# Moving the softmax sums, the z evacuation and two blocks of matmuls at the boundary between head pairs

## The chip, the cores and the metric

The kernel runs on one core of a Trainium2 chip. The metric is the device time of one execution in microseconds. Engines: PE (TensorE, matmuls; PEld is its weight load), DVE (VectorE), ACT (ScalarE), POOL (GpSimd), SP (SyncE, which only issues DMAs here).

## The reference, cut to what matters

One inference step of a two-layer decoder with 1024 prompt tokens and 8 decode tokens, width 1024, 16 heads of 64. Layer 0 is a gated MLP over chunks of 128 positions. Layer 1, on which the change works, is attention with a forgetting decay, and a SiLU gate z:

```python
def forget_attend(q, c_q, q_pos, k, v, c_k, k_pos):
    logits = jnp.einsum('nqhd,nkhd->nhqk', q, k).astype(jnp.float32) * (FA_HEAD_DIM ** -0.5)
    decay = jnp.swapaxes(c_q, 1, 2)[..., :, None] - jnp.swapaxes(c_k, 1, 2)[..., None, :]
    causal = k_pos[None, :] <= q_pos[:, None]
    logits = jnp.where(causal, logits + decay, -jnp.inf)
    p = jax.nn.softmax(logits, axis=-1)
    return jnp.einsum('nhqk,nkhd->nqhd', p.astype(v.dtype), v)
...
    o = o.reshape(n, s, FA_WIDTH)
    return (o * jax.nn.silu(z)) @ w_out + b_out
```

All values are float32. The kernel gets that precision out of a faster matmul format by splitting each operand into a high and a low part and adding three products (`three`, lines 1546 to 1550).

## The kernel before, in words

The attention part works on pairs of heads, `j` = 0 to 7. `phase(j)` exists once for each engine, and each engine runs its own list in order; semaphores tie them. Phase 0 and phase 7 are written out, phases 1 to 6 are a loop. In `phase(j)` PE interleaves two things: the attention of pair j, and the projections k, v, q, z of pair j+1. The projections are 64 `step`s: `step(j+1, q, n)`, with q the kind (0 k, 1 v, 2 q, 3 z) and n = 0 to 15, of which 8 fill the columns of tokens 0 to 511 (half 0) and 8 those of 512 to 1023 (half 1). A step is three matmuls of 128x512. Step n = 0 of a kind runs first eight small matmuls for the decode samples (`sample_cols`, line 1705). Phase 7 has no steps, as there is no pair 8.

The projections use banks 0 and 1 of PSUM in turn. z, half 0 stands in bank 0 and z, half 1 in bank 1, and the next k writes bank 1 first. So the first step of the next phase waits until z, half 1 has been read:

```python
wait(pe, *((S("zs_done"), 4 * j - 1) if q == 0 else (S("ev_h"), 6 * j + 2 * q)))
```

z is read twice: ACT makes its tanh (`z_tanh`, line 773, into `zth`), then DVE's `z_evac` copies bank to `y2T` (line 1229, this one frees the bank) and multiplies by the tanh (line 1231).

The attention of a pair, in PE's order: `peak(j, 0)` to `peak(j, 7)` compute scores once for the row maxima (DVE line 1288 reduces them to `nmin`); `spread` broadcasts those (ACT line 829 copies them to `mb`); `scores(j, c)`, c = 0 to 11, compute the scores again in chunks, DVE's `exponents(j, c)` (line 1313) adds decay and maximum into `parg`, ACT's `probs` (lines 838 and 840) takes the exponential and its high part `p_hi`, POOL's `p_low` (line 506) the low part `p_lo`; `values(j, c)` (lines 1815 to 1817) multiply by v into banks 6 and 7. Chunks 0 to 3 are query half 0, 4 to 11 are half 1. One side of each bank collects o, the other the softmax sums.

After `values(j, 3)` and `values(j, 11)`: DVE's `gate_o` (lines 1322, 1323) multiplies o by the gate z; ACT's `take_sums` (lines 805, 806) copies the sums to `rc`; DVE's `invert` (line 1331, two halves) inverts them, and `divide_o` (line 1336) multiplies. `rc` and `zth` are one place in SBUF:

```python
rc = at("rc", [P, HALF], F32, const_end[0])
zth = at("zth", [P, HALF], F32, const_end[0])
```

so `take_sums(j, 1)` comes after both halves of z of pair j+1, and `invert(j, 1, ...)` and `divide_o(j, 1)` are run by DVE in phase j+1, between its peaks and exponents.

At the boundary also stand: `kq_high` (ACT line 816) and `kq_low` (DVE line 1248), the high and low parts of k (tile KA) and q (tile QA) of the next pair, each ahead of `peak(j+1, 0)`; `transpose_vt` (PE line 1743), which turns v of the next pair into banks 4 and 5; `v_hi` (ACT line 822) and `v_lo` (DVE line 1237), which copy it to `Vst`. `peak(j+1, 1)` writes banks 4 and 5 again and waits for `v_lo`.

Of the kernel before, what the change touches and what calls it, by code (L numbers as in the profile page):

```python
# [15 lines left out]
F32 = mybir.dt.float32  # L16
# [42 lines left out]
def wait(eng, sem, value):  # L59

    if isinstance(value, int) and value <= 0:
        return
    eng.wait_ge(sem, value)


def settle(eng, sem):

    eng.sem_inc(sem, 1)


def trunk(nc, units, w_ada0, w_ada, c_t, x_t, cols_d, ws_t, bs_row, ln_rows, table, cache_k, cache_v, cache_f,
          y_out, ys_out, k_out, v_out, f_out, kqv_s_out, vn_out):
    ctx = ExitStack()
    with ctx:
        sems = {}

        def S(name):
            if name not in sems:
                sems[name] = ctx.enter_context(nc.semaphore(name))
            return sems[name]  # L80
# [175 lines left out]
        def bank(b):  # L256
            return ps[b // 2][:, b % 2, :]
# [5 lines left out]


        KIND = (0, 2, 1, 3)

        def v_block(part, kt, h):

# [334 lines left out]
        def _(act):  # L603
# [192 lines left out]
                settle(act, S("settled"))  # L796
                A(dst[:, cs], src, ACT.Identity, bias=bias).then_inc(S("ev_h"), 1)

            def take_sums(j, half, more):

                act.wait_ge(S("pv_done"), 24 * j + 8 + 16 * half)
                act.wait_ge(S("zs_done"), 4 * j + 4 if half == 0 or not more else 4 * j + 8)
                wait(act, S("o_step"), 8 * j + 4 * half)
                settle(act, S("settled"))
                A(rc[0:HD, :], bank(6)[HD:P, :], ACT.Copy).then_inc(S("o_sums"), 1)
                A(rc[HD:P, :], bank(7)[0:HD, :], ACT.Copy).then_inc(S("o_sums"), 1)

            def kq_high(j, n):

                tile, src = ((KA, kf), (QA, qf))[n]  # L810
                act.wait_ge(S("ev_h"), 6 * j + 4 * n + 2)
                if n == 0:
                    wait(act, S("s_done"), 24 * j)
                for h in range(2):
                    rows = slice(h * HD, (h + 1) * HD)
                    A(tile[rows, h, :], src[rows, :], ACT.Copy).then_inc(S("kq_hi"), 1)

            def v_hi(j):
                act.wait_ge(S("vt_done"), j + 1)
                wait(act, S("pv_done"), 24 * j)  # L820
                settle(act, S("settled"))
                A(Vst[:, 0, :, 0:3:2, :], pair(2).rearrange("p (t h d) -> p t h d", t=TT, h=2), ACT.Copy).then_inc(S("v_hi"), 1)
# [26 lines left out]
            evac(0, 2, 0)  # L849
            evac(0, 2, 1)  # L850
            split_hi(1, 0)
            kq_high(0, 0)
            z_tanh(0, 0)
            kq_high(0, 1)
            act.wait_ge(S("f_out"), 16)
            v_hi(0)
            z_tanh(0, 1)
# [5 lines left out]
            def phase(j, more):  # L863
                if more:
                    split_hi(j + 1, 1)
                    evac(j + 1, 0, 0)
                shift(j, 0)
                if more:
                    evac(j + 1, 0, 1)
                    split_hi(j + 1, 2)  # L870
                    evac(j + 1, 1, 0)
                probs(j, 0)
                probs(j, 1)
                if more:
                    evac(j + 1, 1, 1)
                probs(j, 2)
                probs(j, 3)
                shift(j, 1)
                probs(j, 4)
                if more:  # L880
                    evac(j + 1, 2, 0)
                take_sums(j, 0, more)
                if more:
                    split_hi(j + 1, 3)
                probs(j, 5)
                probs(j, 6)
                if more:
                    evac(j + 1, 2, 1)
                    split_hi(j + 2, 0)
                for c in range(7, 11):  # L890
                    probs(j, c)
                if more:
                    z_tanh(j + 1, 0)
                probs(j, 11)
                if more:
                    kq_high(j + 1, 0)
                    z_tanh(j + 1, 1)
                    kq_high(j + 1, 1)
                    v_hi(j + 1)
                take_sums(j, 1, more)  # L900

            phase(0, True)
            with act.Fori(1, KB - 1) as j:
# [34 lines left out]
        def _(dve):  # L938
# [282 lines left out]
            def z_evac(j, half):  # L1221

                cs = slice(half * HALF, half * HALF + HALF)
                dve.wait_ge(S("z_th2"), 2 * j + half + 1)
                settle(dve, S("settled"))
                if isinstance(j, int) and j == 0:
                    for t in range(2):
                        dve.wait_ge(S(f"scr_x_out{t}"), 16 * TT // 2)
                v.tensor_scalar(y2T[:, j, cs], bank(half), kqvzS[:, 3, j, 8:9], 0.5, ALU.add, ALU.mult).then_inc(S("zs_done"), 1)  # L1229
                dve.wait_ge(S("zs_done"), 4 * j + 2 * half + 1)  # L1230
                v.scalar_tensor_tensor(y2T[:, j, cs], zth[:, :], 1.0, y2T[:, j, cs], ALU.add, ALU.mult)\
                    .then_inc(S("zs_done"), 1)
# [5 lines left out]
                                Vst[:, 0, :, 0:3:2, :].bitcast(F32), ALU.subtract)\  # L1238
                    .then_inc(S("v_hl"), 1)

            def kq_low(j, n):

                tile, src = ((KA, kf), (QA, qf))[n]
                for h in range(2):
                    rows, other = slice(h * HD, (h + 1) * HD), slice((1 - h) * HD, (2 - h) * HD)
                    dve.wait_ge(S("kq_hi"), 4 * j + 2 * n + h + 1)
                    settle(dve, S("settled"))
                    v.tensor_tensor(tile[other, h, :], src[rows, :], tile[rows, h, :].bitcast(F32), ALU.subtract)\
                        .then_inc(S("kq_lo"), 1)

            def y2_low(k):
                if k == 0:
# [49 lines left out]
            def exponents(j, c):  # L1302
                half, kt, off, slot, diag = chunk(c)
                for h in range(2):
                    r = (2 * c + h) % 4
                    dve.wait_ge(S("s_done"), 24 * j + 2 * c + h + 1)
                    wait(dve, S("pv_done"), 24 * j + 2 * c + h - 3)
                    if c in (0, 4) and h == 0:
                        dve.wait_ge(S("mb_ready"), 2 * j + half + 1)
                    if c == 0 and h == 0:  # L1310
                        dve.wait_ge(S("cph_in"), j + 1)
                    settle(dve, S("settled"))
                    v.scalar_tensor_tensor(parg[:, r, off:HALF], ps[1 + slot][:, h, off:HALF], cph[:, h, kt:kt + 1],  # L1313
                                           mb[:, h, off:HALF], ALU.add, ALU.add).then_inc(S("arg_ready"), 1)
# [10 lines left out]
            def invert(j, half, part):  # L1325

                if part == 0:
                    dve.wait_ge(S("o_sums"), 4 * j + 2 * half + 2)
                    settle(dve, S("settled"))
                ps_ = slice(part * HALF // 2, (part + 1) * HALF // 2)  # L1330
                v.reciprocal(rc[:, ps_], rc[:, ps_]).then_inc(S("o_step"), 1)

            def divide_o(j, half):
                cs = slice(half * HALF, half * HALF + HALF)
                dve.wait_ge(S("o_step"), 8 * j + 4 * half + 3)
                v.tensor_tensor(y2T[:, j, cs], y2T[:, j, cs], rc[:, :], ALU.mult).then_inc(S("o_step"), 1)

            split_lo(0, 1)
            evac_s(0, 0)
# [5 lines left out]
            split_lo(0, 3)  # L1345
            evac_s(0, 3)
            split_lo(1, 0)
            kq_low(0, 0)
            z_evac(0, 0)
            kq_low(0, 1)  # L1350
            v_lo(0)
            z_evac(0, 1)

            def phase(j, more):
                later = not isinstance(j, int) or j > 0
                key_decay(j)
                if more:
                    evac_s(j + 1, 0)
# [6 lines left out]
                peak(j, 2)  # L1365
                peak(j, 3)
                peak_round(j, 0)
                if later:
                    invert(j - 1, 1, 0)
                peak(j, 4)  # L1370
                if more:
                    evac_s(j + 1, 1)
# [10 lines left out]
                    evac_s(j + 1, 2)  # L1383
                else:
                    score(0)
                if later:
                    invert(j - 1, 1, 1)
                exponents(j, 3)
                if later:
                    divide_o(j - 1, 1)  # L1390
                exponents(j, 4)
                gate_o(j, 0)
                exponents(j, 5)
# [25 lines left out]
                    score(5)  # L1419
                exponents(j, 11)  # L1420
                if more:
                    kq_low(j + 1, 0)
                    z_evac(j + 1, 1)
                    kq_low(j + 1, 1)
                gate_o(j, 1)
                if more:
                    v_lo(j + 1)

            phase(0, True)
            with dve.Fori(1, KB - 1) as j:  # L1430
# [112 lines left out]
        def _(pe):  # L1543
# [295 lines left out]
            def phase(j, more):  # L1839

                def steps(a, b):
                    for n in range(a, b):
                        if more:
                            step(j + 1, n // 16, n % 16)
# [22 lines left out]
                scores(j, 0)  # L1867
                steps(27, 29)
                scores(j, 1)
                steps(29, 32)  # L1870
                values(j, 0)
                scores(j, 2)
                steps(32, 33)
                values(j, 1)
                steps(33, 35)
                scores(j, 3)
                steps(35, 37)
                values(j, 2)
# [20 lines left out]
                scores(j, 11)  # L1899
                steps(59, 61)  # L1900
                values(j, 10)
                steps(61, 64)
                values(j, 11)
                if more:
                    transpose_vt(j + 1)

            phase(0, True)
            with pe.Fori(1, KB - 1) as j:
# [165 lines left out]
```

## Time and profile before

| | |
|---|---|
| median of 3 runs | 1958.32 us (1958.12 to 1959.09) |
| profiled execution | 1958.12 us, span 1956.6 us |
| PE busy | 1827.5 us, 93% of the span |
| DVE busy | 921.8 us, 47% |
| ACT busy | 606.2 us, 31% |
| POOL busy | 406.6 us, 21% |
| chain that ended last, by engine | PE 77%, DVE 11%, ACT 5%, issue 4%, POOL 2%, DMA 1% |
| mean granted TensorE clock | 0.961 |

Busy shares are means over stages with different limits. The chain that ended last is followed back from the last instruction to whatever released each one. A time in brackets behind a row of the timeline is idle time of that engine just before it, with what ended it; where there is none, the engine had no idle time of note. Rows of the timeline are start and length in microseconds. Matmuls overlap: a 128x512 matmul is shown with 0.39 us, but the next starts 0.23 us behind it.

### The profile page before, as it was taken

The numbers are of one execution on the slowest core, as the hardware profiler recorded it, in microseconds if no ns is written. First come the engines' busy times: TensorE is split into PE (matmuls) and PEld (weight loads), VectorE is DVE, ScalarE is ACT, GpSimd is POOL, SyncE is SP. The second block draws the span as 40 slices with busy tenths as digits, with TensorE's granted clock in tenths as the row PEclk, the third lists the DMA queues.
The fourth block names the chain that finished last, engine by engine and source line by source line (L and its number), as shares of the span: only waits on it lengthen the run. The fifth ranks groups of instructions, "written<-read, shape, count | busy, mean of one in ns | idle before, by whom it ended". The sixth has DMA issues, their size and how long they took to land.

```text
span 1956.6 us, 27923 instructions
## 1 busy us (share of the span) xinstructions
PE 1827.5 (93%) x10256; PEld 1567.6 (80%) x10256; DVE 921.8 (47%) x1423; ACT 606.2 (31%) x962; POOL 406.6 (21%) x424
## 2 busy tenths in 40 slices
PE   7999989999999989998599999999999998779898
PEld 2899989999999988997577878787877877457643
DVE  1533353333323335112724465665656565689662
ACT  0311121111111125112512545364453546252220
POOL 0000021111101000000510524233342524253120
PEclk9999999999999999999789999999999999689998
DMA  7111021221221212220222120211112121328490
GB/s 304 54 43 43 32 76 55 86 77 51 86 86 50 80 54 76 72 80 22 86 89 65 54 76 33 89 50 64 47 71 66 41 86 49 105 98 305 163 414 37
DMA packets 46589, 172.03 MB, mean 88 GB/s; under 512 B 6122, under 2 KB 6762, under 8 KB 45378
## 3 DMA queue, kind: packets, MB, share of 16 engines
q1 hardware_dynamic: 29202, 111.91, 16.7%
q0 software_dynamic: 17328, 59.33, 8.7%
q8 instruction: 37, 0.61, 0.1%
q14 instruction: 22, 0.18, 0.0%
HBM read 145.68 MB, written 17.15 MB: 83 GB/s over the span
## 4 chain that ended last, share of the span: by engine, by line
PE 77%; DVE 11%; ACT 5%; issue 4%; POOL 2%; DMA 1%; DVEq 0%; ACTq 0%; SPq 0%; POOLq 0%
PE bank L1548 18%; PE bank L1550 17%; PE bank L1549 17%; PE bank L1965 3%; PE bank L1647 3%; PE bank L1705 2%; PE bank L1764 2%; PE bank L1815 2%; PE bank L1557 2%; PE bank L1636 2%; PE bank L1794 1%; POOL p_lo L506 1%; PE bank L1817 1%; PE bank L1816 1%; PE bank L1795 1%
## 5 line engine op out<-in xcount | busy, mean ns | idle before, releaser
L1548 PE MATMUL bank<-h_hi,w_lo 128*128 128x344 f32 x1152 | 373.5, 324 | 5.0 <-DVE h_lo L984 4.3
L1549 PE MATMUL bank<-h_lo,w_hi 128*128 128x344 f32 x1152 | 368.1, 320 | 0.0
L1550 PE MATMUL bank<-h_hi,w_hi 128*128 128x344 f32 x1152 | 367.8, 319 | 0.0
L506 POOL TENSOR_TENSOR p_lo<-parg,p_hi 128x512 fp32r<-128x512 f32 (+1 forms) x192 | 203.7, 1075 | 209.4 <-ACT p_hi L840 206.9
L1548 PEld LDWEIGHTS bank<-h_hi,w_lo 128*128 128x128 f32 x1152 | 217.1, 188 | 11.3 <-issue 8.6
L1548 PE MATMUL bank<-x_hi,w_lo 128*128 128x512 f32 x528 | 221.8, 420 | 1.8 <-DVE y2T L1229 1.2
L1549 PEld LDWEIGHTS bank<-h_lo,w_hi 128*128 128x128 f32 x1152 | 217.1, 188 | 0.0
L1550 PEld LDWEIGHTS bank<-h_hi,w_hi 128*128 128x128 f32 x1152 | 216.9, 188 | 0.0
L1550 PE MATMUL bank<-x_hi,w_hi 128*128 128x512 f32 x528 | 209.7, 397 | 0.0
L1549 PE MATMUL bank<-x_lo,w_hi 128*128 128x512 f32 x528 | 208.7, 395 | 0.0
L1548 PE MATMUL bank<-y_hi,w_lo 128*128 128x344 f32 (+1 forms) x512 | 175.8, 343 | 15.2 <-DVE y_lo L1255 8.0
L1313 DVE SCALAR_TENSOR_TENSOR parg<-bank,cph,mb 128x512 f32<-128x512 f32 (+1 forms) x192 | 109.3, 608 | 157.0 <-PE bank L1797 115.2
L1549 PE MATMUL bank<-y_lo,w_hi 128*128 128x344 f32 (+1 forms) x512 | 173.5, 339 | 0.0
L1550 PE MATMUL bank<-y_hi,w_hi 128*128 128x344 f32 (+1 forms) x512 | 173.2, 338 | 0.0
L838 ACT ACTIVATE parg<-parg 128x512 f32<-128x512 f32 (+1 forms) x192 | 98.9, 515 | 174.7 <-DVE parg L1313 174.7
L950 DVE TENSOR_TENSOR w_lo<-raw,w_hi 128x1024 fp32r<-128x1024 f32 x89 | 118.6, 1333 | 64.3 <-ACT w_hi L610 64.3
L443 POOL TENSOR_TENSOR vcur<-V,vr 128x1024 f32<-128x1024 f32 x16 | 33.0, 2063 | 550.5 <-PE bank L1636 327.8
L1550 PEld LDWEIGHTS bank<-x_hi,w_hi 128*128 128x128 f32 x528 | 100.5, 190 | 22.8
L1548 PEld LDWEIGHTS bank<-y_hi,w_lo 128*128 128x128 f32 x512 | 96.9, 189 | 25.1 <-issue 15.0
L1548 PEld LDWEIGHTS bank<-x_hi,w_lo 128*128 128x128 f32 x528 | 102.5, 194 | 17.9 <-DVE y2T L1229 1.2
L1288 DVE CUSTOM_DVE_ANT_0 bank<-bank,ckb 128x256 f32<-128x256 f32 (+7 forms) x128 | 94.8, 780 | 45.6 <-PE bank L1765 45.3
L610 ACT ACTIVATE w_hi<-raw 128x1024 fp32r<-128x1024 f32 x89 | 94.4, 1061 | 65.9 <-PE bank L1550 60.2
(288 smaller groups left out, 2925.7 us busy)
## 6 DMA issues: line engine op xcount, KB each, us to landing
raw<-units SPq DMA_DIRECT2D x105, 512.0 KB, 3.3
ada_ring<-w_ada SPq DMA_DIRECT2D x32, 512.0 KB, 3.5
pages<-cache_k POOLq DMA_DIRECT2D x32, 512.0 KB, 5.5
pages<-cache_v POOLq DMA_DIRECT2D x32, 512.0 KB, 10.8
ada_first<-w_ada SPq DMA_DIRECT2D x8, 1024.0 KB, 12.0
ckb<-scr_c POOLq DMA_DIRECT2D x16, 512.0 KB, 4.4
KX<-KA SPq DMA_DIRECT2D x32, 256.0 KB, 4.2
xT<-x_t SPq DMA_DIRECT2D x1, 4128.0 KB, 28.0
```

Of the source, the lines that this page charges most:

```text
L506: g.tensor_tensor(p_lo[:, r, off:HALF], parg[:, r, off:HALF], p_hi[:, r, off:HALF].bitcast(F32), ALU.subtract).then_inc(S("p_ready"), 1)
L610: A(w_hi[:, slot, :, :], raw[:, slot, :, :], ACT.Copy).then_inc(S("hi_ready"), 1)
L838: A(parg[:, r, off:HALF], parg[:, r, off:HALF], ACT.Exp, scale=SCALE).then_inc(S("p_exp"), 1)
L950: v.tensor_tensor(w_lo[:, slot, :, :], raw[:, slot, :, :], w_hi[:, slot, :, :].bitcast(F32), ALU.subtract)\
L1288: v.tensor_tensor_reduce(out=out, in0=out, in1=ckb[:, h, 0:(qt + 1) * P], scale=-1.0, scalar=3e38, op0=ALU.add, op1=ALU.min, accum_out=nmi ...
L1313: v.scalar_tensor_tensor(parg[:, r, off:HALF], ps[1 + slot][:, h, off:HALF], cph[:, h, kt:kt + 1], mb[:, h, off:HALF], ALU.add, ALU.add).t ...
L1548: mm(out, lhs_lo, rhs_hi, start=first, stop=False)
L1549: mm(out, lhs_hi, rhs_lo, start=False, stop=False)
L1550: return mm(out, lhs_hi, rhs_hi, start=False, stop=last)
L1557: last = mm(bank(g)[0:9, :], scT[:, k, :], ada_first[:, g, k, :], start=(k == 0), stop=(k == KB - 1))
L1647: last = mm(bank(4 + a)[0:9, TH:TH + P], scT[:, k, :], ada_ring[:, a, k, :], start=(k == 0), stop=(k == KB - 1))
L1965: last = mm(bank(6 + h), PZ[:, p, b, :], pages[:, s, p, h * 512:(h + 1) * 512], start=(b == 0 and p == 0), stop=False)
```

## The change

Half 1's sums are taken to the first slot of `parg` instead of `rc`. With that, ACT's and DVE's lists at the end of a phase are put in another order, DVE inverts and divides half 1 at the head of the next phase, and PE's list has `values(0)` one step earlier, `values(1)` one step later in the sequence of steps, and `values(11)` and `transpose_vt` ahead of the last two steps. The same operations are run, as many times as before.

```diff
+        def sums(half):
+            return rc[:, :] if half == 0 else parg[:, 0, :]
...
-            def take_sums(j, half, more):
+            def take_sums(j, half):
                 act.wait_ge(S("pv_done"), 24 * j + 8 + 16 * half)
-                act.wait_ge(S("zs_done"), 4 * j + 4 if half == 0 or not more else 4 * j + 8)
-                wait(act, S("o_step"), 8 * j + 4 * half)
+                if half == 0:
+                    act.wait_ge(S("zs_done"), 4 * j + 4)
                 settle(act, S("settled"))
-                A(rc[0:HD, :], bank(6)[HD:P, :], ACT.Copy).then_inc(S("o_sums"), 1)
-                A(rc[HD:P, :], bank(7)[0:HD, :], ACT.Copy).then_inc(S("o_sums"), 1)
+                A(sums(half)[0:HD, :], bank(6)[HD:P, :], ACT.Copy).then_inc(S("o_sums"), 1)
+                A(sums(half)[HD:P, :], bank(7)[0:HD, :], ACT.Copy).then_inc(S("o_sums"), 1)
@@ ACT, before phase 0 (kq_high now does KA and QA) @@
-            kq_high(0, 0)
+            kq_high(0)
             z_tanh(0, 0)
-            kq_high(0, 1)
@@ ACT, end of a phase @@
                 if more:
-                    kq_high(j + 1, 0)
+                    kq_high(j + 1)
+                take_sums(j, 1)
+                if more:
+                    v_hi(j + 1)
                     z_tanh(j + 1, 1)
-                    kq_high(j + 1, 1)
-                    v_hi(j + 1)
-                take_sums(j, 1, more)
@@ DVE, exponents(j, 0) @@
                     if c == 0 and h == 0:
                         dve.wait_ge(S("cph_in"), j + 1)
+                        wait(dve, S("o_step"), 8 * j)
@@ DVE, invert and divide_o @@
-                v.reciprocal(rc[:, ps_], rc[:, ps_]).then_inc(S("o_step"), 1)
+                v.reciprocal(sums(half)[:, ps_], sums(half)[:, ps_]).then_inc(S("o_step"), 1)
...
-                v.tensor_tensor(y2T[:, j, cs], y2T[:, j, cs], rc[:, :], ALU.mult).then_inc(S("o_step"), 1)
+                v.tensor_tensor(y2T[:, j, cs], y2T[:, j, cs], sums(half), ALU.mult).then_inc(S("o_step"), 1)
@@ DVE, before phase 0 @@
-            kq_low(0, 0)
+            kq_low(0)
             z_evac(0, 0)
-            kq_low(0, 1)
@@ DVE, head of a phase @@
-                later = not isinstance(j, int) or j > 0
+                if not isinstance(j, int) or j > 0:
+                    invert(j - 1, 1, 0)
+                    invert(j - 1, 1, 1)
+                    divide_o(j - 1, 1)
                 key_decay(j)
@@ DVE, between peak_round(j, 0) and peak(j, 4) @@
-                if later:
-                    invert(j - 1, 1, 0)
@@ DVE, around exponents(j, 3) @@
-                if later:
-                    invert(j - 1, 1, 1)
                 exponents(j, 3)
-                if later:
-                    divide_o(j - 1, 1)
@@ DVE, end of a phase @@
                 if more:
-                    kq_low(j + 1, 0)
-                    z_evac(j + 1, 1)
-                    kq_low(j + 1, 1)
+                    kq_low(j + 1)
                 gate_o(j, 1)
                 if more:
                     v_lo(j + 1)
+                    z_evac(j + 1, 1)
@@ PE @@
                 scores(j, 1)
-                steps(29, 32)
+                steps(29, 31)
                 values(j, 0)
+                steps(31, 32)
                 scores(j, 2)
-                steps(32, 33)
+                steps(32, 34)
                 values(j, 1)
-                steps(33, 35)
+                steps(34, 35)
                 scores(j, 3)
...
                 values(j, 10)
-                steps(61, 64)
+                steps(61, 62)
                 values(j, 11)
                 if more:
                     transpose_vt(j + 1)
+                steps(62, 64)
```

## Rows read from the trace of the kernel before

**Rows 1.** Windows, one period of the loop; the columns are in its first line.
```profile
core 0: us, PE busy (x) PEld busy (x) DVE busy (x) ACT busy (x) POOL busy (x), PEclk, DMA share, GB/s
...
1388.57:1475.44 86.87, 84.81 (x458) 69.56 (x457) 51.64 (x87) 42.33 (x72) 31.61 (x31) 1.00 0.19 60
```

**Rows 2.** Waits of PE, whole span: us in total, times, longest one.
```profile
PE bank L1764 <- DVE Vst L1237: 8.8, 7, 1.7
```

**Rows 3.** Timeline of PE at a boundary: start, length, line, operation.
```profile
1394.60 0.22 PE L1815 MATMUL bank<-p_hi,Vst 128*128 128x128 f32 x1
...
1396.12 1.85 PE L1705 MATMUL bank<-x1S,raw 128*128 128x9 f32 x16
1397.84 0.50 PE L1548 MATMUL bank<-x_hi,w_lo 128*128 128x512 f32 x1
...
1402.31 0.23 PE L1765 MATMUL bank<-maskb,identb 128*128 128x128 bf16 x1
1403.74 0.39 PE L1764 MATMUL bank<-KA,QA 128*128 128x256 f32 x1 [1.20 <-DVE Vst L1237]
```

**Rows 4.** Timeline of DVE at the same boundary.
```profile
1394.53 2.47 DVE L1248 TENSOR_TENSOR KA<-kf,KA 64x1024 fp32r<-64x1024 f32 x2 [2.15 <-ACT KA L816]
1397.03 0.75 DVE L1229 TENSOR_SCALAR y2T<-bank,kqvzS 128x512 f32 x1
...
1398.54 2.47 DVE L1248 TENSOR_TENSOR QA<-qf,QA 64x1024 fp32r<-64x1024 f32 x2
1401.04 0.68 DVE L1322 TENSOR_TENSOR y2T<-bank,y2T 64x512 f32 x1
...
1402.46 1.23 DVE L1237 TENSOR_TENSOR Vst<-bank,Vst 128x1024 fp32r<-128x1024 f32 x1
...
1407.00 0.57 DVE L1288 CUSTOM_DVE_ANT_0 bank<-bank,ckb 128x384 f32<-128x384 f32 x1 [0.66 <-PE bank L1765]
```

**Rows 5.** Timeline of ACT at the same boundary.
```profile
1395.49 0.69 ACT L773 ACTIVATE zth<-bank,hbz 128x512 f32<-128x512 f32 x1
1396.08 2.12 ACT L816 ACTIVATE QA<-qf 64x1024 fp32r<-64x1024 f32 x2
1398.22 1.03 ACT L822 ACTIVATE Vst<-bank 128x1024 fp32r<-128x1024 f32 x1
1399.27 0.59 ACT L805 ACTIVATE rc<-bank 64x512 f32<-64x512 f32 x1
```

**Rows 6.** Timelines of POOL at the boundary, and of PE in `values(0)`.
```profile
1393.07 1.00 POOL L506 TENSOR_TENSOR p_lo<-parg,p_hi 128x128 fp32r<-128x128 f32 x2 [2.63 <-ACT p_hi L840]
...
1433.28 0.39 PE L1817 MATMUL bank<-p_hi,Vst 128*128 128x512 f32 x1
1434.21 0.50 PE L1815 MATMUL bank<-p_hi,Vst 128*128 128x512 f32 x1 [0.54 <-POOL p_lo L506]
...
1431.89 3.23 POOL L506 TENSOR_TENSOR p_lo<-parg,p_hi 128x512 fp32r<-128x512 f32 x2
```

**Rows 7.** Timeline of DVE in phase 7 and behind it.
```profile
1669.06 1.21 DVE L1261 COPY qtok<-bank 8x1024 f32<-8x1024 f32 x1 [4.69 <-PE bank L1822]
...
1701.80 1.74 DVE L1331 RECIPROCAL rc<-rc 128x256 f32<-128x256 f32 x1
...
1739.27 3.37 DVE L1331 RECIPROCAL rc<-rc 128x256 f32<-128x256 f32 x2
1742.67 0.69 DVE L1336 TENSOR_TENSOR y2T<-y2T,rc 128x512 f32<-128x512 f32 x1
```

**Rows 8.** Timeline of PE before phase 0, and a window (columns as Rows 1).
```profile
1046.42 1.85 PE L1705 MATMUL bank<-x1S,raw 128*128 128x9 f32 x16
1049.42 0.80 PE L1548 MATMUL bank<-x_hi,w_lo 128*128 128x512 f32 x1 [1.16 <-DVE y2T L1229]
...
1052.15 0.45 PE L1548 MATMUL bank<-x_hi,w_lo 128*128 128x512 f32 x1
...
1049.00:1050.00 1.00, 0.58 (x1) 0.50 (x2) 0.97 (x2) 0.00 (x0) 0.00 (x0) 0.50 0.29 90
```

More of the change, by code:

```diff
@@ L797, in evac, with kq_high @@
                 A(dst[:, cs], src, ACT.Identity, bias=bias).then_inc(S("ev_h"), 1)
-            def take_sums(j, half, more):
+            def take_sums(j, half):
                 act.wait_ge(S("pv_done"), 24 * j + 8 + 16 * half)
-                act.wait_ge(S("zs_done"), 4 * j + 4 if half == 0 or not more else 4 * j + 8)
-                wait(act, S("o_step"), 8 * j + 4 * half)
+                if half == 0:
+                    act.wait_ge(S("zs_done"), 4 * j + 4)
                 settle(act, S("settled"))
-                A(rc[0:HD, :], bank(6)[HD:P, :], ACT.Copy).then_inc(S("o_sums"), 1)
-                A(rc[HD:P, :], bank(7)[0:HD, :], ACT.Copy).then_inc(S("o_sums"), 1)
[L808 to L816, printed above, removed]
+                A(sums(half)[0:HD, :], bank(6)[HD:P, :], ACT.Copy).then_inc(S("o_sums"), 1)
+                A(sums(half)[HD:P, :], bank(7)[0:HD, :], ACT.Copy).then_inc(S("o_sums"), 1)
+            def kq_high(j):
+                for n, (tile, src) in enumerate(((KA, kf), (QA, qf))):
+                    act.wait_ge(S("ev_h"), 6 * j + 4 * n + 2)
+                    if n == 0:
+                        wait(act, S("s_done"), 24 * j)
+                    for h in range(2):
+                        rows = slice(h * HD, (h + 1) * HD)
+                        A(tile[rows, h, :], src[rows, :], ACT.Copy).then_inc(S("kq_hi"), 1)
             def v_hi(j):
@@ L881, in phase @@
                     evac(j + 1, 2, 0)
-                take_sums(j, 0, more)
+                take_sums(j, 0)
                 if more:
@@ L1239, in v_lo, with kq_low @@
                     .then_inc(S("v_hl"), 1)
[L1241 to L1249, printed above, removed]
+            def kq_low(j):
+                for n, (tile, src) in enumerate(((KA, kf), (QA, qf))):
+                    for h in range(2):
+                        rows, other = slice(h * HD, (h + 1) * HD), slice((1 - h) * HD, (2 - h) * HD)
+                        dve.wait_ge(S("kq_hi"), 4 * j + 2 * n + h + 1)
+                        settle(dve, S("settled"))
+                        v.tensor_tensor(tile[other, h, :], src[rows, :], tile[rows, h, :].bitcast(F32), ALU.subtract)\
+                            .then_inc(S("kq_lo"), 1)
             def y2_low(k):
```

## The prediction, made before the change was run

> **What bounds the kernel now.** I read the page first: PE is busy 93% of the span and is 77% of the chain that ended last, so what counts is where PE waits. Then the windows: the span holds a loop over head pairs whose period repeats to a hundredth of a microsecond, and in one period of 86.87 us PE is busy 84.81 at the full clock [rows 1]. So the most that any reordering can win is about 2 us a period. Then the waits of PE: `peak` waits 7 times on DVE's `Vst` low part [rows 2], once for each boundary between two phases. Then the timelines of one boundary between two periods, engine by engine.
>
> At the boundary PE runs `values(11)` from 1394.60, transposes v, runs the sample columns from 1396.12 and starts the token steps at 1397.84 [rows 3]. The 1.72 between the last two is no more than the sample columns' own length (shown as 1.85, with the overlap), and no wait is shown. But the wait is close: the first token step writes bank 1 and needs `z_evac(j+1, 1)`, whose first operation ends at 1397.03 + 0.75 = 1397.78 [rows 4]; PE follows it by 0.06. Six steps on, `peak(0)` runs, and `peak(1)` waits for `v_lo`: the last matmul before it starts at 1402.31 and is normally followed within 0.04, but the next starts at 1403.74 [rows 3]. That costs 1.39 us a period. The second loss is in `values(0)`: head 1 could start 0.23 after 1433.28 and starts at 1434.21, when `p_lo` lands: 0.70 [rows 6].
>
> **What the change does, part by part.**
>
> (1) The sums of half 1 go to `parg[:, 0, :]`, so `take_sums(j, 1)` needs no wait for the z of the next pair, and ACT and DVE can be reordered around it. The slot is free then (`pv_done` at 24j+24 covers its last reader), and its next writer, `exponents(j+1, 0)`, comes 25 us later. Cost nothing.
>
> (2) Order of ACT at the boundary. KA, QA, sums, Vst, tanh in place of KA, tanh, QA, Vst, sums. Same instructions: tanh of half 1 moves from 1395.49 to behind QA (2.1), the sums (1.2) and Vst (1.03): it ends near 1400.5, 1.7 before DVE gets to it in (3) [rows 5].
>
> (3) Order of DVE at the boundary. The first operation of `z_evac(j+1, 1)` moves behind three others. KA low still ends at 1397.00 (1394.53 + 2.47). Then QA low 2.50, `gate_o` 1.42 (both from start to start of the next: 1398.54, 1401.04, 1402.46), `v_lo` 1.23: 1402.17; the tanh of (2) is ready before. Then 0.75: 1402.92, and PE can write bank 1 at 1402.98 instead of 1397.84: **5.14 later** [rows 4]. Nothing lets PE go around it: the token step is the next matmul in its order.
>
> (4) PE's own end: `values(11)` is put ahead of steps 62 and 63. Two steps are six matmuls at 0.23, 1.38, so PE arrives at 1394.60 - 1.38 = 1393.22, while `p_lo` of the second head ends only at 1393.07 + 1.00 = 1394.07 [rows 3, 6]: `values(11)` ends near 1394.5 (three matmuls behind that), then transposes (0.9), two steps (1.4) and sample columns (1.7) near 1398.6. The 0.7 lost here is hidden, because PE then waits for (3) until 1402.98 anyway: a new wait of **4.4 us** per boundary.
>
> (5) What that gives back: `v_lo` now ends before PE gets to `peak(1)`, so the 1.39 vanish. Net 5.14 - 1.39 = **3.75** per boundary. Behind 1402.17 DVE has both z operations (1.51, from 1397.03 to 1398.54), then the inversion, 3.37 + 0.69 [rows 7]: 1407.8. What followed `v_lo` before, up to `peak(1)` and a weight split, took from 1403.69 to 1406.34 (1407.00 less the 0.66 idle [rows 4]), 2.65; it now ends near 1410.4. PE's `peak(2)` matmuls come at 1407.00 + 3.75 = 1410.75. So the inversions at the head of the phase are just covered, with 0.3 to spare; uncovered they would cost at most their 4.1. The two places they leave were idle time of DVE in the periodic phases: nothing gained.
>
> Boundaries of this kind: into phases 1 to 6, six: 6 x 3.75 = **+22.5**.
>
> (6) `values(0)` is put one step (0.70) earlier. Its head 1 stays tied to `p_lo` [rows 6], which hangs on `scores(0)` through DVE, ACT and POOL and not on PE's place: it starts at the same 1434.21, but step 31 (0.70) comes after instead of before. `values(1)` did not wait before, so nothing is won by the extra step ahead of it. **+0.70** in each of phases 0 to 6: +4.9. Bounds: -4.9, if `p_lo` came earlier by as much, to +4.9.
>
> (7) The clock. Where PE ran sample columns and then waited (1046.42 to 1049.42, 3.0 us), the granted clock fell to 0.50, that is 1.2 GHz, and the six matmuls from 1049.42 to 1052.15 took 2.73 instead of 6 x 0.23: 1.35 lost [rows 8]. In the periodic boundaries the same columns without the wait (1.72) did not lower it (1.00 [rows 1]). The new stretch of sample columns and wait is 6.1 us, twice the one that lowered it. So I take 1.4 for each of six: **+8.4**. Bounds: 0, and all 18 matmuls of the six steps at 0.43 instead of 0.23: 3.6 each.
> The Trainium skill (TensorE: Matmul & The Clock Gate, Part 1) says that the slow clock is the default and activity releases it, so that idling alone brings it back; by that the fall would come at every such boundary, and the trace agrees where it shows a wait of this sort (0.50 behind the 3.0 us).
>
> (8) The prologue (before phase 0). There both z halves of pair 0 come late from PE, and DVE has idle time ahead of the first, into which QA low now falls. The restart of PE at 1049.42 waited 1.16 for `y2T` [rows 8]; one operation of 2.50 less ahead of it removes that wait. -1.2, and the slow clock behind it probably goes too (-1.35): **-2.5**; bounds 0 and -2.5.
>
> (9) Phase 7 has no token steps. There the inversion moves into the time in which DVE waited 4.69 for PE's `turn` (4.1 fit), and the 1.74 that `invert` took at 1701.80, on the chain that ended last, just ahead of `exponents(3)`, is gone [rows 7]. `turn` waits for z whole, which is now DVE's last operation of the old phase, and starts perhaps half a microsecond earlier. Together **-2.1**; bounds 0 and -4.
>
> Sum: 22.5 + 4.9 + 8.4 - 2.5 - 2.1 = +31.2. The profiled execution took 1958.12 us (span 1956.6), and the median of the runs is 1958.32, 0.01% above it; from 1958.1 this gives **1989.3 us**.
>
> **Rivals.**
>
> *A: the new wait comes, the clock does not fall.* For: it fell in none of the periodic boundaries. Against: rows 8. 1989.3 - 8.4 = 1980.9.
>
> *B: the clock stays down until the peaks.* The bound of (7), 3.6 each: +13.2, 2002.5. For: after a longer wait the release may come later. Against: behind 1049.42 it was back in under 3 us.
>
> *C: `values(0)` gains.* If the wait for `p_lo` is pulled along, (6) turns to -4.9: 1979.5. For: POOL took 3.23 for two heads from 1431.89, against 1.00 for the two small ones, so its pace is not fixed. Against: nothing that it waits for is moved.
>
> *D, faster: bank 1 is not what PE waits for.* The place is the first token step of a period. If `z_evac(j+1, 1)` were through when PE arrives, the removed 6 x 1.39 = 8.3, the 2.5 and the 2.1 would count against 4.9: 1958.1 - 8.0 = 1950.1. It decides when wait and clock together cost under 8.0 / 6 = 1.3 us at a boundary. Against: the order on DVE puts 5.1 us of work ahead of it, each piece with its row.
>
> *E: only part of the wait appears*, say half, through an overlap that I overlooked on PE's or DVE's side: about 2 us less at each of six boundaries, and with it a rarer fall of the clock: near 1973.
>
> **How the numbers follow.** Forecast 0.62, A 0.12, B 0.10, C 0.06, D 0.03, E 0.07. Predicted is the forecast's 1989.3. A range from 1977 to 2001 leaves out D, most of E and most of B, and takes in A, C and the bounds of (9). A change of 0.2% (3.9 us) is about what measurements of this kernel tell from none. Faster by more than that has D alone, 0.03; within it lies a wait of E's kind that just balances what is removed, 0.02; slower 0.95.
>
> **What would show it.** In the profile after: a wait of PE at the token steps (line of `hi, lo` matmuls) for DVE `y2T` of `z_evac`, six times about 4.4 us; no wait of `peak(1)` for `Vst` in those phases; a period of about 92.7 us (86.87 + 3.75 + 0.70 + 1.4); a granted clock under 1.00 behind each boundary; in `values(0)` a wait for `p_lo` about twice as long; phase 7 some 2 us shorter. The prediction is wrong if the period stays at 87 or below, which would mean that bank 1 is free in time; or if the wait is there and the inversions, not the clock, take the rest, to be seen as PE waiting for `nmin` at `peak(2)` or `peak(3)`.

## The result and the profile after

| | before | changed |
|---|---|---|
| median | 1958.22 us (1954.28 to 1959.09, 4 runs) | 1991.11 us (1987.82 to 1995.51, 4 runs) |
| profiled execution, span | 1956.6 us | 1991.9 us |
| mean granted clock | 0.961 | 0.954 |

The changed kernel takes 1.0173 times as long, 95% interval 1.0149 to 1.0198: slower by 33 us. The forecast was 1989.3.

First the waits of PE over the whole span (us in total, times, longest one); the wait of [rows 2] is in the second line here.

```profile
PE bank L1547 <- DVE y2T L1232: 25.6, 7, 4.2
...
PE bank L1763 <- DVE Vst L1240: 2.0, 1, 2.0
```

The seven waits for `Vst` are down to the one of phase 7, which has no token steps. In their place PE waits seven times at a token step for `y2T`, that is for `z_evac`'s first operation: six times 4.2 us and once 0.2 us (before phase 0). PE at one boundary, to be laid beside [rows 3]:

```profile
1412.23 0.33 PE L1814 MATMUL bank<-p_hi,Vst 128*128 128x128 f32 x1 [0.27 <-POOL p_lo L510]
...
1415.45 1.85 PE L1704 MATMUL bank<-x1S,raw 128*128 128x9 f32 x16
1421.54 0.79 PE L1547 MATMUL bank<-x_hi,w_lo 128*128 128x512 f32 x1 [4.24 <-DVE y2T L1232]
1422.13 0.63 PE L1548 MATMUL bank<-x_lo,w_hi 128*128 128x512 f32 x1
...
1425.55 0.42 PE L1547 MATMUL bank<-x_hi,w_lo 128*128 128x512 f32 x1
```

From the sample columns to the token steps PE now needs 6.09 us, not 1.72. Nine matmuls then take 4.01 us, 0.59 for the first and 0.43 for each other one, where the next starts 0.23 behind it at the full clock. DVE at the same boundary, beside [rows 4]:

```profile
1413.18 2.47 DVE L1251 TENSOR_TENSOR KA<-kf,KA 64x1024 fp32r<-64x1024 f32 x2 [2.15 <-ACT KA L820]
1415.68 2.47 DVE L1251 TENSOR_TENSOR QA<-qf,QA 64x1024 fp32r<-64x1024 f32 x2
1418.18 0.68 DVE L1326 TENSOR_TENSOR y2T<-bank,y2T 64x512 f32 x1
...
1419.60 1.23 DVE L1240 TENSOR_TENSOR Vst<-bank,Vst 128x1024 fp32r<-128x1024 f32 x1
1420.74 0.74 DVE L1232 TENSOR_SCALAR y2T<-bank,kqvzS 128x512 f32 x1
...
1422.13 3.36 DVE L1335 RECIPROCAL parg<-parg 128x256 f32<-128x256 f32 x2
1425.65 0.69 DVE L1340 TENSOR_TENSOR y2T<-y2T,parg 128x512 f32 x1 [0.17 <-DVE parg L1335]
...
1428.24 0.30 DVE L1291 CUSTOM_DVE_ANT_0 bank<-bank,ckb 128x128 f32<-128x128 f32 x1 [1.68 <-PE bank L1764]
```

DVE works from KA's low part to the end of the division with no gap but the 0.17 inside it. z's first operation ends at 1421.48, PE follows at 1421.54. At `peak(0)` DVE is idle for 1.68: the inversions are hidden. ACT was not what z waited for; its tanh is through at 1419.28:

```profile
1418.59 0.69 ACT L777 ACTIVATE zth<-bank,hbz 128x512 f32<-128x512 f32 x1
```

The windows of this boundary (columns as in [rows 1]) show the granted clock, the third number from the end:

```profile
1417.00:1419.00 2.00, 0.30 (x3) 0.21 (x2) 1.96 (x3) 1.95 (x3) 0.00 (x0) 0.94 0.97 238
1419.00:1421.00 2.00, 0.00 (x0) 0.00 (x0) 1.97 (x3) 1.22 (x2) 0.00 (x0) 0.50 0.99 246
...
1423.00:1425.00 2.00, 2.00 (x6) 1.61 (x5) 2.00 (x2) 0.00 (x0) 0.00 (x0) 0.50 0.01 2
1425.00:1427.00 2.00, 2.00 (x9) 1.53 (x9) 1.40 (x4) 0.00 (x0) 0.00 (x0) 0.85 0.00 0
```

It falls to half (1.2 GHz) while PE waits, and comes back only after PE has worked again for 4.0 us here (1421.54 to 1425.55). In `values(0)`, beside [rows 6], the second head waits nearly twice as long:

```profile
1456.90 0.40 PE L1816 MATMUL bank<-p_hi,Vst 128*128 128x512 f32 x1
1458.54 0.50 PE L1814 MATMUL bank<-p_hi,Vst 128*128 128x512 f32 x1 [1.24 <-POOL p_lo L510]
```

1.64 us from start to start, 0.93 before: 0.71 more.

Where the 35.3 us between the two spans are can be read off one marker, the `key_decay` copy with which DVE opens a phase. In the changed kernel the inversions (4.1 us) stand ahead of it.

| stretch | before | changed | difference |
|---|---|---|---|
| start to the copy of phase 1 | 1141.49 | 1145.05 | +3.6, of it 4.1 the moved marker |
| phases 1 to 6 | 522.71 | 561.16 | +38.5 |
| copy of phase 7 to the end | 292.40 | 285.69 | -6.7, of it 4.1 the moved marker |

A period is 93.53 us in the mean, against 86.87 where nothing disturbs it before. (The mean before is 87.12: the clock fell once there too, in phase 1, whose period is 88.42.)

### The profile page after: what moved, and what is told of

The parts are those of the page before. It is cut to its first block, busy times and chain, and to the rows that moved or that the text cites. A ratio compares the mean times of both kernels' runs of the same rounds, so it can differ in the third digit from the quotient of the medians.

```text
span 1991.9 us, 27915 instructions
## 1 busy us (share of the span) xinstructions
PE 1839.8 (92%) x10256; PEld 1573.7 (79%) x10256; DVE 922.4 (46%) x1423; ACT 607.5 (31%) x962; POOL 406.0 (20%) x424
## 4 chain that ended last, share of the span: by engine, by line
PE 77%; DVE 12%; ACT 4%; issue 4%; POOL 2%; DMA 1%; DVEq 0%; ACTq 0%; SPq 0%; POOLq 0%
PE bank L1547 18%; PE bank L1549 17%; PE bank L1548 17%; PE bank L1646 3%; PE bank L1966 3%; PE bank L1704 2%; PE bank L1763 2%; PE bank L1556 2%; PE bank L1814 2%; PE bank L1635 1%; PE bank L1793 1%; POOL p_lo L510 1%; PE bank L1794 1%; PE bank L1816 1%; PE bank L1815 1%
## 5 line engine op out<-in xcount | busy, mean ns | idle before, releaser
L1547 PE MATMUL bank<-x_hi,w_lo 128*128 128x512 f32 x528 | 227.2, 430 | 26.2 <-DVE y2T L1232 25.6
L1548 PE MATMUL bank<-x_lo,w_hi 128*128 128x512 f32 x528 | 213.0, 403 | 0.0
L1548 PEld LDWEIGHTS bank<-x_lo,w_hi 128*128 128x128 f32 x528 | 104.5, 198 | 16.3
```

The source lines that it names most:

```text
L1547: mm(out, lhs_lo, rhs_hi, start=first, stop=False)
L1548: mm(out, lhs_hi, rhs_lo, start=False, stop=False)
```

## The experiments

All ratios are to the kernel before. Periods are the mean over phases 1 to 6, from the same marker; 0.2% is 3.9 us.

| kernel | median us | ratio (95% interval) | period | wait at the token steps |
|---|---|---|---|---|
| changed | 1991.11 | 1.0173 (1.0149 to 1.0198) | 93.53 | 4.2 |
| values back | 1983.42 | 1.0128 (1.0111 to 1.0144) | 92.31 | 4.2 |
| PE's tail back | 1993.69 | 1.0182 (1.0165 to 1.0199) | 93.51 | up to 5.2 |
| z back | 1985.89 | 1.0143 (1.0126 to 1.0159) | 91.92 | none |
| 22 extra matmuls | 1983.22 | 1.0126 (1.0109 to 1.0143) | 92.47 | 0.4 |
| 24 extra matmuls | 1981.02 | 1.0131 (1.0110 to 1.0152) | 91.40 | under 0.1 |
| inversions among the peaks | 1990.32 | 1.0176 (1.0157 to 1.0195) | 93.55 | 4.2 |
| z back, inversions among the peaks | 1962.50 | 1.0028 (1.0017 to 1.0040) | 87.85 | none |
| before, v_lo ahead of gate_o | 1944.99 | 0.9947 (0.9931 to 0.9963) | 85.53 | |
| and scores(2) ahead of values(0) | 1942.12 | 0.9926 (0.9907 to 0.9945) | 84.78 | |
| and prologue, head of phase 7 | 1940.88 | 0.9920 (0.9903 to 0.9936) | 84.8; the last 88.8, as its end marker stands behind 4.1 of inversions | |

**values back.** From the changed kernel:

```diff
-                steps(29, 31)
+                steps(29, 32)
                 values(j, 0)
-                steps(31, 32)
                 scores(j, 2)
-                steps(32, 34)
+                steps(32, 33)
                 values(j, 1)
-                steps(34, 35)
+                steps(33, 35)
```

> The changed kernel with values(0) and values(1) put back to their old places; all else as changed. Theory (the move costs one step in each of phases 0 to 6): head 1 of values(0) waits 0.9 us from start to start instead of 1.64, seven phases lose 0.70 us less each, 4.9 us less in all: near 1986 us against 1991. Rival (the move hides the wait for p_lo): 4.9 us more, near 1996. The wait of about 4.2 us at the first token step stays in both.

Faster, as the theory has it; the rival falls. The wait in `values(0)` is 1.07 from start to start (expected 0.93):

```profile
1451.69 0.39 PE L1816 MATMUL bank<-p_hi,Vst 128*128 128x512 f32 x1
1452.76 0.50 PE L1814 MATMUL bank<-p_hi,Vst 128*128 128x512 f32 x1 [0.68 <-POOL p_lo L510]
```

So the wait itself gives 0.57 us a phase, about 4 us in all. The median moved by 7.7. The rest of the 1.22 by which the period is shorter goes with the clock: behind the six boundaries 44 matmuls ran slow here and 62 in the changed kernel, at 0.2 us each 3.6 us. The waits at the token steps are the same 4.2, so I take this for luck of the place in time and not for a price of `values(0)`; no run tests it.

**PE's tail back.**

```diff
-                steps(61, 62)
+                steps(61, 64)
                 values(j, 11)
                 if more:
                     transpose_vt(j + 1)
-                steps(62, 64)
```

> The changed kernel with PE's last two steps back ahead of values(11) and transpose_vt; ACT and DVE as changed. Theory (the wait ends with DVE's z_evac, wherever PE stands): PE reaches the wait some 0.7 us earlier, waits about 4.9 instead of 4.2 us, and the time stays at 1991 within the noise of 2 to 4 us. Rival (z is late because PE finishes z, half 1 too late for ACT's tanh): the wait shrinks by about 1.4 us at six boundaries, 8 us less: near 1983.

No difference that is told apart, and PE waits longer (4.8 to 5.2) for the same event: z's place on DVE decides, and PE's own order at the end is neither cost nor gain.

**z back.** As in the diff above, undone on ACT, DVE and PE at the end of a phase, with the sums in `parg`:

```diff
-                    kq_low(j + 1)
+                    kq_low(j + 1, (0,))
+                    z_evac(j + 1, 1)
+                    kq_low(j + 1, (1,))
                 gate_o(j, 1)
                 if more:
                     v_lo(j + 1)
-                    z_evac(j + 1, 1)
```

> The changed kernel with the ends of the phases on ACT, DVE and PE in their old order (z of half 1 between KA and QA, steps 61 to 63 ahead of values(11)); sums still in parg, inversions still at the head of the next phase, values(0) still early. Theory (the inversions at the head, 4.1 us, were covered by the new wait alone): the wait at the token steps is gone and the clock stays at 1.00, but PE now waits at step 8 or the peaks for DVE, about 2.4 us beyond the old 1.4 us loss: period near 90.0, total near 1973. Rival (the late z is the whole cost and the inversions are free): period 87.6, total near 1959.

The wait for `y2T` is gone, and yet only 5 us come back. The rival (inversions free) is out by 27 us, my own number by 13. PE at a boundary:

```profile
1418.45 0.40 PE L1550 MATMUL bank<-x_hi,w_hi 128*128 128x512 f32 x1
1421.05 0.50 PE L1548 MATMUL bank<-x_hi,w_lo 128*128 128x512 f32 x1 [2.20 <-DVE kqvzS L1217]
```

Start to start 2.60, so 2.37 lost: step 8 needs the sample columns of k to have been read from bank 0, and that small DVE copy stands behind the inversions. With 86.87 + 0.71 + 2.37 the period would be 89.95, as I expected (90.0). It is 91.92, and here too the clock fell behind each boundary (six times, at this one right behind the wait of 2.20), where I had expected it to stay at 1.00: two waits, of 1.2 (for `Vst`) and 2.2 us, with 2.1 us of work between them.

**22 and 24 extra matmuls.** Nobody reads what they write:

```diff
                     pe.wait_ge(S("lo_ready"), U_B + 4 * j + q + 1)
+                    if q == 0 and not (isinstance(j, int) and j < 2):
+                        for i in range(22):
+                            mm(bank(0)[:, P:HALF], w_hi[:, slot, i % KB, :], x_hi[:, i % KB, P:HALF], start=True, stop=True)
                     last = sample_cols(bank(q % 2)[:, 0:9], slot, hS if q >= 2 else x1S)
```

> The changed kernel with 22 extra matmuls of 128x384 ahead of the sample columns of k in phases 1 to 6, into columns of bank 0 that are overwritten later: work that nobody reads, about 3.8 us, so that PE is busy in most of the 4.2 us in which it waited. Theory (the slow clock of 2.0 to 2.4 us a boundary comes from idling): the granted clock stays at 1.00 behind the boundaries, the period is about 91.2 instead of 93.4, total near 1978. Rival (the slow clock comes from something else at the boundary): period and total as the changed kernel, 1991 or a little more.

> As the kernel with 22 extra matmuls, but 24, so that 0.07 us of the wait are left instead of 0.41. With 22 the clock still fell at four boundaries (periods 93.0) and stayed at the others (periods 91.4). Theory (idling next to the sample columns lowers the clock, and 0.41 us beside them is at the edge): it falls at none or one, the periods are 91.4 (86.87 + 3.75 + 0.70), total near 1980. Rival (the boundary lowers the clock whatever PE does there): as with 22, every second boundary, 1983.

With 22, PE waits 0.40 to 0.42 at each of the six boundaries, but the clock still falls at four of them, so the forecast of a period of 91.2 failed. One with the fall:

```profile
1415.07 1.85 PE L1704 MATMUL bank<-x1S,raw 128*128 128x9 f32 x16
1417.33 0.58 PE L1547 MATMUL bank<-x_hi,w_lo 128*128 128x512 f32 x1 [0.41 <-DVE y2T L1232]
1417.70 0.63 PE L1548 MATMUL bank<-x_lo,w_hi 128*128 128x512 f32 x1
```

The next boundary of the same run has the same wait and no fall; the phase behind the fall took 93.00, that behind the other 91.37. With 24 a wait of 0.04 to 0.08 is left, which still ends with z, and the clock falls at none of the six. Four phases in windows:

```profile
1233.68:1325.03 91.35, 89.46 (x481) 73.56 (x480) 51.76 (x88) 42.51 (x71) 31.62 (x31) 1.00 0.18 57
1325.03:1416.44 91.41, 89.55 (x483) 73.64 (x482) 51.78 (x88) 42.51 (x71) 31.60 (x31) 1.00 0.18 57
1416.44:1507.81 91.37, 89.47 (x481) 73.60 (x480) 51.77 (x89) 42.53 (x71) 31.59 (x31) 1.00 0.18 57
1507.81:1599.24 91.43, 89.55 (x483) 73.64 (x482) 51.79 (x89) 42.52 (x71) 31.61 (x31) 1.00 0.18 57
```

91.40 is the changed kernel's period without the clock: 86.87 + 0.71 + 3.82. So the slow clock cost it 93.53 - 91.40 = 2.13 us a boundary, and the kernel that does more work on PE is about 10 us faster. (The 3.82 is what is left of 91.40, so these two figures come from one period.) Against 22 matmuls the gain of 24 is seen in the periods; the two intervals overlap. The Trainium skill (TensorE: Matmul & The Clock Gate, Part 1) has it that activity releases the slow clock; the traces agree in so far as more work in the wait kept it up, with 1.00 at every boundary here and 0.50 in the windows above.

**inversions among the peaks.**

```diff
-                if not isinstance(j, int) or j > 0:
-                    invert(j - 1, 1, 0)
-                    invert(j - 1, 1, 1)
-                    divide_o(j - 1, 1)
                 key_decay(j)
...
                 peak_round(j, 0)
+                if later:
+                    invert(j - 1, 1, 0)
                 peak(j, 4)
+                if later:
+                    invert(j - 1, 1, 1)
...
                 peak_round(j, 1)
+                if later:
+                    divide_o(j - 1, 1)
                 exponents(j, 0)
```

> The changed kernel with the two inversions and the division of half 1 moved from the head of the phase in among the peaks (behind peak_round 0, behind peak 4, behind peak_round 1); z still late. Theory (at the head they are hidden behind the wait for z): the wait of 4.2 us and the period of about 93.4 stay; phase 7, where the head hid them too, loses up to 2 us: 1991 to 1993. Rival (the inversions at the head cost their own 2.4 to 4.1 us on top): 14 to 25 us less, 1966 to 1977.

Neither time nor period moved: with z late, the inversions at the head are free. The loss of up to 2 us in phase 7 is not seen in the time; in the trace the stretch from the end of KA's low part to `values(11)` of phase 7 is 0.8 longer. The places among the peaks are not quite the old ones: before, the second inversion and the division stood around `exponents(3)`.

**z back, inversions among the peaks.** Both edits.

> Both at once: old order of the ends of the phases on ACT, DVE and PE, and the inversions among the peaks; what is left of the change are the sums in parg, values(0) one step early and the prologue's order. Theory (late z and inversions at the head are two covers of one stall, so that only both together bring the time back): waits of peak(1) for Vst as before, period 86.87 + 0.70 = 87.6, total 1958.2 + 4.9 - 2.5 = 1960.6. Rival (something else of the change costs too, such as the sums' place): 1970 or more.

28 us come back, where the edits alone gave 5 and 1 (the 1 is within the noise). The period is 87.85, 0.27 above the forecast 87.58; the ratio stands for +5.5 us (3.3 to 7.8) against +2.4 expected, of which the longer period explains 1.6. One phase:

```profile
1314.94:1402.70 87.76, 85.00 (x456) 69.53 (x456) 51.85 (x88) 42.60 (x71) 31.64 (x31) 1.00 0.19 59
```

The rival (1970 or more) is out: the place of the sums in `parg` and what else is left cost at most a few microseconds beyond `values(0)`, and what the change loses is, for the most part, the order of DVE's work at the boundary. In the period 0.10 of the 0.27 stands at the token steps, which start 1.82 behind the sample columns and not 1.72; the rest was not traced.

**Before, v_lo ahead of gate_o**, and on top of it **scores(2) ahead of values(0)**:

```diff
                 exponents(j, 11)
...
-                gate_o(j, 1)
                 if more:
                     v_lo(j + 1)
+                gate_o(j, 1)
...
                 steps(29, 32)
+                scores(j, 2)
                 values(j, 0)
-                scores(j, 2)
                 steps(32, 33)
```

> The kernel before with one swap on DVE: v_lo of the next pair ahead of gate_o of half 1. Theory (peak(1) waits for v_lo 1.39 us a boundary, and gate_o's 1.42 us ahead of it are not needed by anyone soon): that wait goes, period 86.87 - 1.39 = 85.5, six boundaries and a part of phase 7: 1950 against 1958. Rival (peak(1) or the steps behind it then wait for the DVE work that gate_o pushes back): no change, 1958.

> The swap of v_lo and gate_o, and scores(2) put ahead of values(0) on PE, which gives POOL 0.67 us more for p_lo of head 1. Theory: the wait of 0.70 us in values(0) nearly goes as well, seven times: period near 84.8, total near 1945. Rival (values(0) is not what limits there, because p_lo is late by more or the wait moves to values(1)): 1950.

Both faster than before. The first takes 1.34 from the period (86.87 to 85.53; 1.39 expected), the second 0.75 more (84.78; 0.70 expected), and the waits of [rows 2] and [rows 6] are gone from these phases. Two phases of the second kernel; PE is busy in all but 0.33 us:

```profile
1310.20:1394.95 84.75, 84.42 (x457) 69.40 (x456) 51.61 (x87) 42.31 (x71) 31.49 (x31) 1.00 0.19 62
1394.95:1479.73 84.78, 84.45 (x457) 69.42 (x457) 51.61 (x87) 42.35 (x71) 31.48 (x31) 1.00 0.20 62
```

**And prologue, head of phase 7**: the two parts of the change that gain, put on the kernel above.

```diff
             kq_high(0, 0)
+            kq_high(0, 1)
             z_tanh(0, 0)
-            kq_high(0, 1)
...
             kq_low(0, 0)
+            kq_low(0, 1)
             z_evac(0, 0)
-            kq_low(0, 1)
...
-                later = not isinstance(j, int) or j > 0
+                later = not isinstance(j, int) or 0 < j < KB - 1
+                if not more:
+                    invert(j - 1, 1, 0)
+                    invert(j - 1, 1, 1)
+                    divide_o(j - 1, 1)
                 key_decay(j)
```

> The kernel before with the swap of v_lo and gate_o, scores(2) ahead of values(0), and the two parts of the change that win: KA and QA both ahead of the first z before phase 0, and in phase 7 alone the inversions of pair 6 at its head. Theory: the prologue gives 2.5 us and the head of phase 7 about 2 us on top of the version without them (ratio 0.9926 to before): 4 to 5 us less, ratio near 0.990. Rival (they won only beside the late z): no gain, 0.9926.

Expected were 4 to 5 us, and the medians differ by 1.2: 0.9920 against 0.9926, give or take 0.0017 and 0.0019, so whether these two parts gain here is not told apart. In the profile the wait before phase 0 is 0.17 where the kernel before has 1.16 [rows 8], which is 1.0 us, and phase 7 takes 77.4 us from the end of KA's low part to `values(11)` instead of 78.1. The clock gave nothing: without these two parts it had not fallen there either, although sample columns and wait are those of [rows 8], to 0.01 us:

```profile
1047.61 1.85 PE L1705 MATMUL bank<-x1S,raw 128*128 128x9 f32 x16
1050.61 0.50 PE L1548 MATMUL bank<-x_hi,w_lo 128*128 128x512 f32 x1 [1.16 <-DVE y2T L1229]
1050.95 0.39 PE L1549 MATMUL bank<-x_lo,w_hi 128*128 128x512 f32 x1
```

These are rows of *scores(2) ahead of values(0)*; *v_lo ahead of gate_o* shows the same. In both, 4.2 us pass from the first token step to `peak(0)`; in the kernel before it was 5.54, by the six slow matmuls. So the fall in [rows 8] is not bound to that wait. This version, at 1940.88 us, beats both kernels of the change; it is about 50 us faster than the changed one.

## Why the prediction was right, point by point

- *(3), (4): bank 1 free 5.14 later, a wait of 4.4.* Right: 4.24, six times, and released by the operation and in the order that was worked out. Of the 0.15 by which it is shorter, 0.09 is z's first operation, which starts 1.14 behind the start of `v_lo` and not 1.23, and the rest is PE, which comes 0.05 later to it.
- *(5): net 3.75 a boundary, and the inversions just covered.* Right: 3.82 with the clock kept up. The inversions were covered, with 1.68 of idle time instead of 0.3, since the slow clock holds PE back too; with 24 extra matmuls and the clock at 1.00 it is 0.14, so "just covered" was right as well. What the prediction did not say is that the first to suffer without the cover is step 8, behind the copy of the sample columns, and not the peaks.
- *(6): 0.70 a phase.* Right: 0.71 in the changed kernel's own rows; undoing it gave 0.57.
- *(7): the clock falls at each of the six boundaries.* Right that it falls; **the term was mis-sized**: 1.4 us a boundary forecast, 2.13 measured (changed against 24 extra matmuls), 12.8 us in all instead of 8.4. I took the price from the one place in [rows 8] where six matmuls ran slow. Here 6 to 14 did (12, 8, 14, 9, 6, 13), as the return of the clock falls at another point of the steps each time. That place was also weaker ground than I took it for: the same 3.0 us of columns and wait left the clock at 1.00 in the two kernels above. Rival A (no fall) is out by this, rival B (3.6 each) too.
- *(8): prologue, -2.5.* From the sample columns to `peak(0)` it is 6.24 against 8.54, so -2.3 between these two executions, but only 1.0 of it belongs to the change: the wait is 0.2 instead of 1.2. The other 1.3 is the fall of the clock, which two kernels with the old prologue did not have. The first token steps of the changed kernel:

```profile
1047.67 1.85 PE L1704 MATMUL bank<-x1S,raw 128*128 128x9 f32 x16
1049.69 0.50 PE L1547 MATMUL bank<-x_hi,w_lo 128*128 128x512 f32 x1 [0.18 <-DVE y2T L1232]
```

- *(9): phase 7, -2.1.* The size is near, the account is not whole. From the end of KA's low part to `values(11)` phase 7 takes 79.8 before and 76.9 in the changed kernel, 2.9 less. Between `values(0)` and `values(11)` it is 1.8, the inversion of 1.74 that (9) named. The peaks take 0.4 more. The rest, 1.5, (9) does not have: without token steps it is `peak(0)` that waits for QA's low part, and z, 1.5 us of DVE's work, no longer stands ahead of it. Before, then changed:

```profile
1661.66 0.47 PE L1764 MATMUL bank<-KA,QA 128*128 128x128 f32 x1 [4.79 <-DVE QA L1248]
...
1698.29 0.33 PE L1763 MATMUL bank<-KA,QA 128*128 128x128 f32 x1 [2.58 <-DVE QA L1251]
```

  With z back this gain is gone (`peak(0)` comes 4.07 behind KA's low part, as before, and not 2.55); with the inversions among the peaks it stays.
- The sum by the measured terms: 6 x 3.82 + 7 x 0.71 + 6 x 2.13 - 2.3 - 2.9 = 35.5. Two things come in that are not the change's: the changed kernel's execution was 1.25 late already at the sample columns before phase 0 (1047.67 against 1046.42; the other kernels, of either order, lie between 1044.7 and 1047.6), and the kernel before lost 1.55 to the clock in its phase 1. 35.5 + 1.25 - 1.55 = 35.2; the spans differ by 35.3, the medians by 32.9. The forecast of +31.2 is 1.7 short of the medians and 4.3 short of these terms, nearly all of it clock. The profiled execution of the changed kernel was 2.3 us above its median (1993.37 against 1991.11), so that the forecast came so near is in part luck. Rival C falls with *values back*, D and E with the 4.2 us in the trace.

## What to carry to other kernels

When an operation that frees a buffer of the bounding engine is moved behind others, add up the work that now stands ahead of it and compare with what the bounding engine has left before it needs the buffer: here 5.1 us of small DVE operations against no margin at all (PE already followed z by 0.06 before, and so it does behind the wait). Two delays that run side by side hide each other, so undoing one of them gives back little; only the kernel without both says what each cost. And a wait of the matmul engine costs more than its length: price the slow clock behind it from several places and executions, not from one.

## What the runs showed of the hardware

Two things I had not expected. First, the same stretch on PE does not always bring the same clock. Behind the sample columns and a wait of 0.40 to 0.42 us it fell at four boundaries of six (22 extra matmuls). With 0.04 to 0.08 left of the wait it fell at none of six. With 1.16 of wait before phase 0 it fell in the kernel before and in neither of the two kernels with the same prologue, and behind a wait of 0.16 it fell once each in *z back* and in *z back, inversions among the peaks*. So at the boundary less idle time made a fall rarer, but the rows of PE don't tell when one comes.

Second, a fall has a price that depends on where it comes: the same kernel lost between 6 and 14 slow matmuls at its six boundaries, which may be why its runs spread over 7.7 us; that link was not tested.
